# A recurrent mixer and mixture-of-experts block on one core: output weights prepared inside the chunk loop, zero stores moved, expert rows transposed mid-block

**Profiler page.** The page is one execution under the profiler, slowest core; times in us unless marked ns, Lnnn a source line. Parts: engine busy times, 40 slices in busy tenths (PEclk is TensorE's granted clock), DMA queues, the critical chain, the costliest instruction groups (busy, mean ns, idle before and its releaser), DMA issues. The chain is left out here.

```text
span 2835.9 us, 38892 instructions
## 1 busy us (share of the span) xinstructions
PE 2344.2 (83%) x11447; PEld 1891.9 (67%) x11448; DVE 1582.7 (56%) x1911; ACT 1204.2 (42%) x1650; POOL 1165.1 (41%) x1104
## 2 busy tenths in 40 slices
PE   6789949989699999987399960999999999999930
PEld 2358836667588888876388850777878777777720
DVE  1221136665287787888622233575565577676739
ACT  1422236654144444444211111555555556465624
POOL 1533321111165555566322215345343546345535
PEclk9889979999899999988699975999999999999965
DMA  8959933345744546521333315576585777877738
GB/s 300 353 213 347 365 145 137 140 149 205 245 149 151 185 143 214 164 64 45 99 119 134 132 60 156 181 271 255 211 291 220 274 274 282 305 267 257 294 142 354
DMA packets 313981, 587.95 MB, mean 207 GB/s; under 512 B 21632, under 2 KB 144632, under 8 KB 310411
## 3 DMA queue, kind: packets, MB, share of 16 engines
q1 hardware_dynamic: 267354, 415.51, 42.6%
q0 software_dynamic: 37296, 137.46, 12.9%
q10 hardware_dynamic: 9216, 33.56, 2.9%
HBM read 447.99 MB, written 138.46 MB: 207 GB/s over the span
## 5 line engine op out<-in xcount | busy, mean ns | idle before, releaser
L2186 DVE TENSOR_TENSOR e_w_lo<-e_raw,e_w_hi 128x2048 fp32r<-128x2048 f32 x128 | 375.8, 2973 | 117.3 <-ACT e_w_hi L2125 108.7
L2125 ACT ACTIVATE e_w_hi<-e_raw 128x2048 fp32r<-128x2048 f32 x192 | 357.2, 1908 | 150.1 <-issue 86.6
L2093 POOL TENSOR_TENSOR e_w_lo<-e_raw,e_w_hi 128x2048 fp32r<-128x2048 f32 x64 | 329.5, 5169 | 141.8 <-ACT e_w_hi L2125 134.4
L1587 PE MATMUL fill_ps<-h_slice,fill_w 128*128 128x512 f32 x864 | 224.9, 408 | 0.0
L2271 PE MATMUL e_gate_ps<-e_w_hi,e_x_hi 128*128 128x512 f32 x384 | 160.9, 419 | 40.8 <-DVE e_x_lo L2203 39.6
L1587 PEld LDWEIGHTS fill_ps<-h_slice,fill_w 128*128 128x128 f32 x864 | 160.7, 194 | 30.4
L1521 PE MATMUL h_bank<-qf_mid,kf_mid 128*128 128x128 f32 x768 | 153.5, 282 | 22.8 <-DVE score L1410 19.3
L1311 POOL TENSOR_TENSOR kf_mid<-kf_mid,pf 128x256 f32<-128x256 f32 x80 | 84.3, 1053 | 196.4 <-PE h_bank L1521 167.5
L2271 PE MATMUL e_up_ps<-e_w_hi,e_x_hi 128*128 128x512 f32 x384 | 157.5, 410 | 0.0
L2271 PE MATMUL e_up_ps<-e_w_lo,e_x_hi 128*128 128x512 f32 x384 | 156.0, 406 | 0.0
L2271 PE MATMUL e_up_ps<-e_w_hi,e_x_lo 128*128 128x512 f32 x384 | 155.7, 406 | 0.0
(11 more groups left out here) (375 smaller groups left out, 5541.7 us busy)
## 6 DMA issues: line engine op xcount, KB each, us to landing
e_raw<-in_expert_w_gate SPq DMA_DIRECT2D x128, 512.0 KB, 6.6
e_raw<-in_expert_w_up SPq DMA_DIRECT2D x128, 512.0 KB, 8.0
e_raw<-in_expert_w_down SPq DMA_DIRECT2D x64, 1024.0 KB, 6.5
h_slice<-hh SPq DMA_DIRECT2D x80, 512.0 KB, 6.1
fill_w<-w SPq DMA_DIRECT2D x36, 1024.0 KB, 5.8
ada<-in_ada_w SPq DMA_DIRECT2D x12, 2048.0 KB, 13.7
ybuf<-e_y ACTq DMA_DIRECT2D x48, 512.0 KB, 6.7
hh<-h_st POOLq DMA_DIRECT2D x32, 512.0 KB, 6.6
```

Of the source, the lines that this page charges most:

```text
L1587: mm = pe.matmul(fill_ps[u % 2][:], f_w[u % 3][:, k, a, :], hs[:, k, b, :], start=(k == 0 and term == 0), stop=(k == KD - 1 and term == 2))
L2093: pool.tensor_tensor(w_lo[p][:], raw[p][:], w_hi[p][:].bitcast(F32), ALU.subtract).then_inc(lo_done[p], 1)
L2125: nc.scalar.activation(w_hi[p][:], raw[p][:], ACT.Copy).then_inc(hi_done[p], 1)
L2186: dve.tensor_tensor(w_lo[p][:], raw[p][:], w_hi[p][:].bitcast(F32), ALU.subtract).then_inc(lo_done[p], 1)
```

**Timings so far.**

- time, median of 3 runs: 2839.56 us (2836.2 to 2841.27)
- profiled execution: its own time / its span: 2837.49 us / 2835.9 us
- busy share PE, DVE, ACT, POOL: 83%, 56%, 42%, 41%
- HBM read, written: 447.99 MB, 138.46 MB: 207 GB/s over the span
- 200 to 300 us (projections): PE busy, DMA share: 100.00 us, 0.89
- 355.58 to 382.19 us (end of the projections): PE idle: 26.61 us
- 900 to 1000 us (chunks with fill): PE, DVE, ACT busy, DMA share: 96.69, 79.73, 48.66 us, 0.60
- 1280 to 1345 us (chunks without fill): PE, DVE busy, DMA share: 44.64, 61.15 us, 0.16
- 1380 to 1400 us (start of the output phase): PE busy, granted clock, DMA: 1.12 us, 0.50, 322 GB/s
- 1400 to 1500 us: PE busy, granted clock: 85.24 us, 0.87
- 2000 to 2400 us (experts): PE, DVE busy, granted clock, DMA: 387.69, 250.92 us, 0.98, 256 GB/s

**Computes.**

```python
h = rms_norm(x, norm_mix_w) * (1 + sc_mix) + sh_mix              # 2048 tokens x 1024
proj = h @ w_in                                                   # x_lru, y_lru, q, f_fwd, f_bwd, v_in, g
lru = rms_norm((rg_lru(fwd) + rg_lru(bwd)) * gelu(y_lru), norm_lru_w)
hg = rms_norm(hgrn2(fwd) + hgrn2(bwd), norm_hgrn_w) * silu(g)     # 8 heads of 64
x = x + g_mix * (concat([lru, hg]) @ w_out)
h = rms_norm(x, norm_ffn_w) * (1 + sc_ffn) + sh_ffn
# router: best of 4 groups, 2 of its 8 experts; blocks of 128 rows of one expert
y[block] = (silu(h[block] @ w_gate[e]) * (h[block] @ w_up[e])) @ w_down[e]
out = rms_norm(x + g_ffn * combine(y), final_norm_w)
```

**Modification.**

- The 32 stores of zeros (512 KB each) go from `mix_lru_inputs` to the chunk loop, two in each chunk, from SyncE's queue instead of GpSimd's.
- In chunks 1 to 8 one 512 KB piece of `w_out` is loaded, scaled (VectorE, at level 2), copied (ScalarE, level 4), subtracted (VectorE, level 6) and stored to a scratch `wo2` (1 MB). After the last fill product (chunk 12) the eight pieces are loaded back, 8 MB, into `h_slice` and `fill_w`, and the output phase reads them there.
- In an expert window the rows of w+1 are transposed after the second of the four gate/up pieces of w, and turned and split ahead of `e_sg` on ScalarE and of `e_prod` on VectorE; `e_x_hi` and `e_x_lo` have two buffers.

```diff
@@ mix_lru_inputs, gpsimd @@
-            pool.memset(zeros[:], 0.0).then_inc(zero_set, 1)
-                    pool.dma_start(t["ybuf"][(SURE + u) * P:(SURE + u + 1) * P, :].rearrange("p (h n) -> p h n", h=2),
-                                   zeros[:].unsqueeze(1).to_broadcast([P, 2, BANK])).then_inc(zero_out, 16)
-            pool.wait_ge(zero_out, 16 * 32)
@@ mix_chunks, sync, body(n, r, i) @@
+                    if 2 <= n <= KD + 1:
+                        q.wait_ge(wo_lo, n - 1)
+                        q.dma_start(t["wo2"][n - 2], wo_part[:].bitcast(F32)).then_inc(wo_out, 16)
+                    if 1 <= n <= KD:
+                        q.dma_start(wo_raw[:].rearrange("p h n -> p (h n)"), t["w_out"][0, (n - 1) * P:n * P, :]).then_inc(wo_raw_in, 16)
                     if not is_last(n):
...
                         store(n - 1, 1 - r)
+                    for u in range(2 * n, 2 * n + 2):
+                        q.dma_start(t["ybuf"][(SURE + u) * P:(SURE + u + 1) * P, :].rearrange("p (h n) -> p h n", h=2),
+                                    zeros[:].unsqueeze(1).to_broadcast([P, 2, BANK])).then_inc(zero_out, 16)
+                    if n == FILLED:
+                        q.wait_ge(f_mm, UNITS)
+                        q.wait_ge(wo_out, 16 * KD)
+                        for k in range(KD):
+                            dst = hs[:, 2 * k:2 * k + 2, :, :] if k < CT else f_w[k - CT][:].rearrange(
+                                "p k a n -> p (k a n)").rearrange("p (h a n) -> p h a n", h=2, a=2)
+                            q.dma_start(dst.bitcast(F32), t["wo2"][k]).then_inc(g["wo_in"][k], 16)
@@ mix_chunks, scalar, level l @@
+                        if l == 4 and 1 <= n <= KD:
+                            act.wait_ge(wo_scaled, n)
+                            act.wait_ge(wo_out, 16 * (n - 1))
+                            nc.scalar.activation(wo_part[:, :, 0, :], wo_raw[:], ACT.Copy).then_inc(wo_hi, 1)
@@ mix_chunks, vector, level l @@
+                            if l == 2:
+                                dve.wait_ge(wo_raw_in, 16 * n)
+                                dve.scalar_tensor_tensor(out=wo_raw[:], in0=wo_raw[:], scalar=g["cols"][:, at:at + 1],
+                                                         in1=g["gates"][:, 0, :].rearrange("p (h n) -> p h n", h=2),
+                                                         op0=ALU.mult, op1=ALU.mult).then_inc(wo_scaled, 1)
+                            if l == 6:
+                                dve.wait_ge(wo_hi, n)
+                                dve.tensor_tensor(wo_part[:, :, 1, :], wo_raw[:], wo_part[:, :, 0, :].bitcast(F32),
+                                                  ALU.subtract).then_inc(wo_lo, 1)
@@ phase_output @@
-                q.dma_start(wo[:, k, :], t["w_out"][0].rearrange("(k p) n -> p k n", p=P)[:, k, :]).then_inc(done, 16)
-                nc.scalar.activation(wo_hi[:, k, :], wo[:, k, :], ACT.Copy).then_inc(wo_hi_done, 1)
-                dve.scalar_tensor_tensor(out=wo[:, k, :], in0=wo[:, k, :], scalar=g["cols"][:, at:at + 1],
-                dve.tensor_tensor(wo_lo[:, k, :], wo[:, k, :], wo_hi[:, k, :].bitcast(F32), ALU.subtract).then_inc(wo_split, 1)
-                        pe.wait_ge(wo_split, k + 1)
+                        pe.wait_ge(g["wo_in"][k], 16)
@@ phase_experts, scalar @@
-                act.wait_ge(gu_mm, v)
+                act.wait_ge(gu_mm, pos(v - 1))
...
                 split(w + 1, range(EARLY))
+                turned(w + 1, 1 - r)
                 act.wait_ge(gu_mm, w + 1)
                 act.wait_ge(prod_done, w)
                 nc.scalar.activation(sg[:], gate_ps[:], ACT.Silu).then_inc(sg_done, 1)
-                turned(w + 1)
                 split(w + 1, range(EARLY, GU))
@@ phase_experts, tensor, for p in range(GU) @@
                     mm.then_inc(w_used[p], 1)
-                turn(w + 1, 1 - r, i + r)
+                    if p == EARLY - 1:
+                        turn(w + 1, 1 - r, i + r)
```

More of the change, by code:

```diff
@@ L345, in persistent2, with persistent3 @@
     g["token"] = sb("token", [P, TOK_TILES], I32)
+def persistent3(nc, ctx, g):
+    sb = lambda n, s, d=F32: ctx.enter_context(nc.sbuf_tensor(n, s, d))
     g["window"] = sb("window", [1, 4, WINDOWS + 3], I32)
@@ L391, in phase_mix @@
     mix_sem = own.enter_context(semaphores(nc))
+    g["hs"] = own.enter_context(nc.sbuf_tensor("h_slice", [P, KD, 2, BANK], F32R))
     with ExitStack() as ctx:
@@ L394, in phase_mix @@
         g["lam_neg"] = sb("lam_neg", [P, 2, 8])
-        g["hs"] = sb("h_slice", [P, KD, 2, BANK], F32R)
         g["h_in"] = [mix_sem(f"h_in{k}") for k in range(KD)]
@@ L401, in phase_mix @@
             mix_scans(nc, t, g)
-        mix_chunks(nc, t, g)
+    g["fill_w"] = [own.enter_context(nc.sbuf_tensor(f"fill_w{i}", [P, KD, 2, P], F32R)) for i in range(4)]
+    g["wo_in"] = [mix_sem(f"wo_in{k}") for k in range(KD)]
+    mix_chunks(nc, t, g)
 def mix_lru_inputs(nc, t, g):
@@ L424, in mix_lru_inputs @@
         stage = [sb(f"xy_stage{i}", [P, BANK]) for i in range(3)]
-        zeros = sb("zeros", [P, BANK])
         sp_ = [sb(f"softplus{i}", [P, 8]) for i in range(5)]
@@ L428, in mix_lru_inputs @@
         hi_done, lo_done, mm_done, evac, h_used = (sem(n) for n in ("w_hi_done", "w_lo_done", "xy_mm", "xy_evac", "xy_h_used"))
-        zero_set, zero_out, ea, lb_exp, chain = (sem(n) for n in ("zero_set", "zero_out", "softplus_exp", "lb_exp", "xy_chain"))
+        ea, lb_exp, chain = (sem(n) for n in ("softplus_exp", "lb_exp", "xy_chain"))
         block = ctx.enter_context(nc.Block())
@@ L459, in _ @@
                 weights(p)
-            pool.memset(zeros[:], 0.0).then_inc(zero_set, 1)
-            pool.wait_ge(zero_set, 1)
             for gi in range(8):
@@ L1075, in mix_chunks @@
         hs, h_in, lbt = g["hs"], g["h_in"], g["lbt"]
-        f_w = [sb(f"fill_w{i}", [P, KD, 2, P], F32R) for i in range(3)]
+        f_w = g["fill_w"]
+        zeros = sb("zeros", [P, BANK])
+        wo_raw, wo_part = sb("wo_raw", [P, 2, BANK]), sb("wo_part", [P, 2, 2, BANK], F32R)
+        wo_raw_in, wo_scaled, wo_hi, wo_lo, wo_out = (sem(n) for n in ("wo_raw_in", "wo_scaled", "wo_hi", "wo_lo", "wo_out"))
+        zero_set, zero_out = sem("zero_set"), sem("zero_out")
         f_stage = [sb(f"fill_stage{i}", [P, BANK]) for i in range(3)]
@@ L1269, in body @@
                         store(n - 1, 1 - r)
+                    if n == 0:
+                        q.wait_ge(zero_set, 1)
+                    for u in range(2 * n, 2 * n + 2):
[8 more added lines that the diff above has]
+                            q.dma_start(dst.bitcast(F32), t["wo2"][k]).then_inc(g["wo_in"][k], 16)
                 for n in range(CHUNKS):
                     body(n, n % 2, n // 2)
+                q.wait_ge(zero_out, 16 * 32)
                 store(CHUNKS - 1, 1)
@@ L1301, in _ @@
                 keys(0, 0, 0)
+                pool.memset(zeros[:], 0.0).then_inc(zero_set, 1)
                 def body(n, r, i):
@@ L1484, in body @@
                         take(n, r, l - 1)
+                        if 1 <= n <= KD:
+                            k = n - 1
+                            at = (V_NORM_LRU + k) if k < CT else (V_NORM_HG + k - CT)
+                            if l == 2:
[7 more added lines that the diff above has]
+                                                  ALU.subtract).then_inc(wo_lo, 1)
                         if not is_first(n):
@@ L1632, in phase_output, with wo @@
         rt_ps = ctx.enter_context(nc.psum_tensor("rt_ps", [P, BANK], F32))
-        wo = sb("wo", [P, KD, D])
-        wo_hi, wo_lo = sb("wo_hi", [P, KD, D], F32R), sb("wo_lo", [P, KD, D], F32R)
+        def wo(k, part, h):
+            if k < CT:
+                return g["hs"][:, 2 * k + h, part, :]
+            return g["fill_w"][k - CT][:].rearrange("p k a n -> p (k a n)")[:, (2 * h + part) * BANK:(2 * h + part + 1) * BANK]
         m_hi, m_lo = ([sb(f"merged_{part}{i}", [P, KD, P], F32R) for i in range(2)] for part in ("hi", "lo"))
@@ L1646, in phase_output @@
         st = [sb(f"stat{i}", [P, 8]) for i in range(2)]
-        wo_in, wr_in, wo_done, wr_done, bias_ps, bias_done = (sem(n) for n in (
-            "wo_in", "wr_in", "wo_done", "wr_done", "bias_ps", "bias_done"))
+        wr_in, wr_done, bias_ps, bias_done = (sem(n) for n in ("wr_in", "wr_done", "bias_ps", "bias_done"))
         m_in, xr_in, x2_out, xh_out = sem2("m_in"), sem2("xr_in"), sem2("x2_out"), sem2("xh_out")
@@ L1653, in phase_output @@
         lru_mm, passed = sem("lru_mm"), sem("o_passed")
-        wo_in2, wo_hi_done, wo_split, m_hi_done, m_split = (sem(n) for n in ("wo_in2", "wo_hi_done", "wo_split", "m_hi_done", "m_split"))
+        m_hi_done, m_split = sem("m_hi_done"), sem("m_split")
         block = ctx.enter_context(nc.Block())
@@ L1658, in _ @@
         def _(q):
-            for k, done in ((slice(0, CT), wo_in), (slice(CT, KD), wo_in2)):
```

(47 more changed lines are left out.)

**After the run.** Faster: a run takes 0.62% less time than it did.

The changed kernel takes 2821.9 us (median of 3 runs, 2820.13 to 2822.0), against 2839.56: a ratio of 0.9938, 95% interval 0.9915 to 0.996, which is 17.7 us less. The profiled execution took 2822.0 us, its span is 2820.4 us.

The account below looks back on a forecast made before the run. The prediction took TensorE to bound most of the program, but not three places where the change acts. Its terms summed as -20 - 5 + 8 + 10 + 2 = -5 us, giving 2834 us, range 2800 to 2860.

Parts of the forecast that it names:

- Experts: Expert windows: turning rows first makes TensorE's 33.4 us of waits for `e_x_lo` change name, not vanish; +2 us.
- Start of the output phase: Output phase start: with weights already in place, the first product waits only for activations and their split; about -20 us.
- Chunks 1 to 8: Chunk loop: added VectorE scaling (about 1.2 us) and subtraction (2.0 us) charged at 1 us a chunk; +8 us.
- Chunk 13: Chunk 13: 8 MB and two zero stores, some 28 us, delay chunk 14's inputs on the same queue; +10 us.
- Projections: End of projections: TensorE's 26.61 us idle behind GpSimd's last loads and stores shrinks without the zeros; -5 us.

**Why the time moved, and where the prediction was right or wrong.**

The change made the kernel 17.7 us faster (0.9938). **The expert part is the main cause.** Put alone into the kernel before, it took 11.0 us off (2826.62 against 2837.58 us, ratio 0.9963); everything else together left the time where it was (2839.29 us, ratio 0.9996), because what it won at the start of the output phase it paid back earlier. By the ratios the two are 10.5 and 1.1 us; that does not quite add up to 17.7, but the sum of 11.6 us lies just within the interval of the whole, 11 to 24 us. The expert stage's own gain varies: it was 14.4 us in the profile of the changed kernel, 12.2 and 5.3 us in those of two close variants with the same expert code.

**Experts: +2 us was forecast, -14.4 us came. This is the step that failed.** The prediction said that the wait would change its name rather than go away, and it did: 35.9 us of waits for `e_x_lo` became 24.2 us for `e_prod` and 11.4 us of gaps behind the transposes, for which the profile names no other engine. All of TensorE's idle time between the first and the last window fell only from 40.5 to 35.6 us, and in the whole stage from 60.8 to 54.3 us. What it priced at nothing was TensorE's clock. In the kernel before, each late window had one idle stretch of about 2.3 us, and the granted clock stood at its lower level of 1.2 GHz for 70.7 us of the stage, in 14 spells. With the rows turned ahead of `e_prod`, the stretch is cut in two by four transposes (1.50 and 1.26 us in one such window), and the lower level holds for 45.6 us in 7 spells. Some of that time TensorE is idle anyway, most of all at the end of the stage; the time in which it worked at the lower level fell from 52.5 to 30.8 us. Half of that difference, 10.9 us, and 6.5 us of idle time make up the gain, less 2.9 us more of other time. Over the profiles of these two kernels and six variants the stage less idle time less half of the time at work at the lower level is 875 to 878 us, while the stage itself ranges from 947 to 964. With the transposes moved but the old order kept on VectorE and ScalarE, there was one wait of up to 2.6 us again, 68.2 us at the lower clock, a stage of 963.5 us and no gain.

That the division of the wait keeps the clock up is read from these profiles. Take the places between the first and the last window where TensorE idled 2 us or more in all, idle stretches less than 2 us apart counted as one place. Where one stretch alone was 2 us or longer, the clock fell in it or within 3 us behind it in 55 of 64 places; where the time was split so that each stretch was shorter, in 14 of 31. The 2 us only sort the places; they are no limit that a run has shown. So the split helps often, not always. No run held the idle time fixed and varied its division alone, and with the same expert code the time at the lower level still ranged from 45.6 to 62.0 us. The Trainium skill, in "TensorE: Matmul & The Clock Gate", section "HAM oscillation — how this bites in real kernels", counts the cost of time at the lower clock as that time × (1 − 1.2/2.4). The near-constant rest in these eight profiles agrees, and so does the pace of the gate and up products: 0.43 us apart at the lower level, 0.23 us at the full one.

**Start of the output phase: -20 us was forecast, -26.7 us came.** The mechanism was right in the main: the load, scaling, copying and subtracting of `w_out`, done in advance, leave the path. But more had been waited for: the term was too small because the router weights and the first activations, which had queued behind 4 MB of `w_out`, now come earlier too: the wait for `wr` went from 18.92 to 7.44 us. The first output product began at 1413.03 us instead of 1416.46, although the loop ended 23 us later than before.

**Chunks 1 to 8: +8 us was forecast, +7.4 us came.** VectorE's added operations there measure 1.27 and 1.20 us a chunk, 20 us in all, and a bit over a third of it reached TensorE. The forecast charged 2.0 us for the subtraction, read from eight operations in the output phase. Five of those ran beside GpSimd's work on the activations and took 2.05 to 3.36 us, the last three without it 1.21 us, about what the loop's take. The zero stores are no part of the 7.4 us: with them taken out of the loop again the eight chunks took the same 318.3 us. VectorE's work was not separated from ScalarE's and from the weights' own traffic. Nor is the size sharp: over one profile each, the eight chunks took 306.3 to 310.9 us in four kernels without this work and 318.2 to 318.3 us in four with it.

**Chunk 13: +10 us was forecast, +6.3 us came over chunks 13 and 14.** The forecast was a stall of chunk 14's inputs behind the 8 MB and two zero stores on the same queue, and the queue was the reason: with the 8 MB spread over three chunks both went back to 34.4 and 34.3 us. With the 8 MB in one piece but the zero stores out of the loop, the two chunks together were also only 0.9 us longer than before, so it took both. The new wait is 11.8 us long, but it swallows waits for VectorE that the chunk had before.

**Projections: -5 us was forecast, +4.1 us came. The sign was wrong.** The forecast took 5 us off TensorE's idle time at the end of that phase, for the zero stores no longer in GpSimd's queue. That idle time stayed, 26.61 before and 25.67 us after, so the zero stores had not been what made it. And the products became 2.7% slower, 259 instead of 266 in 60 us at the same full clock. Neither the missing zero stores (put back: 258) nor a shift of all tiles by 2.6 KB (266) explains it; what stays is the 64-byte shift of `h_slice` (the tile that holds one operand of every one of these products) or something else in the changed kernel, and this is open.

The forecast of 2834 us missed by 12 us. By the two profiles, the experts missed by -16.4 us; the other four terms missed by -6.7, -0.6, -3.7 and +9.1 us, which nearly cancel, by luck. Another +8.0 us lies in stages that the forecast had no term for, +3.2 ahead of the projections, +2.7 in the scans, +1.1 in routing and +1.3 in the combination among them. Those stages vary from run to run: the first projection product began between 178.4 and 185.2 us over the profiles.

**What to carry to other kernels.**

When a wait of TensorE only changes its place, look at how long each single stretch is and not only at the sum: about the same idle time in shorter pieces, with matmuls between them, can keep the granted clock up, and here that was worth more (10.9 us) than the idle time saved (6.5 us). Preparation moved from a phase's start into an earlier loop is charged in the loop for the part that the busiest engine feels, so count both sides: here 26 us won at the phase's start came to nothing in the kernel's time without the expert part. A bulk load back should be spread, since small loads issued behind it on the same queue come late. Before a duration is taken from a trace as the price of an operation, look at what the other engines did beside it. And a changed allocation order can alter the pace of matmuls that the edit does not touch, so compare such stages too.

**What the runs showed of the hardware.**

- TensorE, full and at the granted clock of 1.00, ran 128x512 float32r projection products at two paces: 266 or 267 in 60 us in the four kernels with `lam_neg` allocated ahead of `h_slice`, and 258 or 259 in the four with the change's allocation, from one trace of each.
- 8 MB in eight transfers of 1 MB, issued within 6 us, held back 256 KB loads on the same queue enough to make an 11.8 us wait, with two stores of 512 KB ahead of them, and 9.2 us without these; in parts of 2 and 3 MB they made none.
- VectorE and GpSimd slow each other down in subtractions. VectorE's 128x2048 subtraction for `e_w_lo` took 2.28 to 2.30 us in all 85 cases of the kernel before in which GpSimd did not do one of its own for `e_w_lo` beside it; in the 43 others it took up to 6.71 us, with a median of 4.5. From the second window on, TensorE idled over 1.2 us ahead of the gate products 15 times, and 13 times one of VectorE's subtractions ahead of that had taken 4.96 to 6.71 us.
- One of these late windows, in the kernel before, began with the transfers: ScalarE's two copies waited for the expert's raw weights. VectorE's two subtractions took 8.06 us behind them. The second copy ended at 2463.10 us, so VectorE did not wait for it; the first subtraction took 5.86 us beside GpSimd's, and the second, alone, 2.28 us:

```profile
2457.24 1.92 ACT L2125 ACTIVATE e_w_hi<-e_raw 128x2048 fp32r<-128x2048 f32 x1 [2.94 <-DMA e_raw<-in_expert_w_up]
2461.18 1.92 ACT L2125 ACTIVATE e_w_hi<-e_raw 128x2048 fp32r<-128x2048 f32 x1 [2.02 <-DMA e_raw<-in_expert_w_up]
2453.84 9.19 POOL L2093 TENSOR_TENSOR e_w_lo<-e_raw,e_w_hi 128x2048 fp32r<-128x2048 f32 x2 [0.91 <-issue]
2459.32 5.86 DVE L2186 TENSOR_TENSOR e_w_lo<-e_raw,e_w_hi 128x2048 fp32r<-128x2048 f32 x1 [4.28 <-ACT e_w_hi L2125]
2465.10 2.28 DVE L2186 TENSOR_TENSOR e_w_lo<-e_raw,e_w_hi 128x2048 fp32r<-128x2048 f32 x1
```
